# Hybrid decoder step: two page subtractions from GpSimd to VectorE, a later state scaling, four K tiles by column parts

## The chip, the cores and the metric

The kernel runs on all eight NeuronCores of one Trainium2 chip. Each core works on its own 64 prompt tokens and on one of the eight sampled sequences (8 tokens), so 72 tokens a core, and no core waits for another. The metric is the device time in microseconds of the slowest core. PE is TensorE, DVE VectorE, ACT ScalarE, POOL GpSimd and SP SyncE. A semaphore is a counter: an instruction adds one when it is complete, another engine waits for a value.

## What is computed

One decoder layer with two groups of heads. One input projection feeds latent attention (8 heads over a KV latent of width 256, for the sampled tokens 16 cached pages of 128 positions as well) and a Mamba-2 mixer (8 heads, state of 128). The outputs are joined, projected, added to the input, and go through a squared-ReLU MLP. Cut from the reference:

```python
p = jax.nn.softmax(s, axis=-1).astype(c_kv.dtype)
return jnp.einsum('bhqk,bkr->bqhr', p, c_kv)              # attention over the latent
...
return dec[..., None, None] * h + st, h                   # state scaled by its decay, then added to
...
u = jax.nn.relu(jnp.einsum('bld,df->blf', rmsnorm(x, g), w_up))
return jnp.einsum('blf,fd->bld', u * u, w_down)           # "up" and "down" stage, 4096 wide
...
y_prompt = rmsnorm(xp, norm_final)
```

## The kernel before

All products that matter are made in split precision. A float32 operand x is parted into a high part (ACT copies it to the type fp32r) and a low part (x minus the high part, a subtraction on DVE or POOL), and PE adds high x high, low x high and high x low. Each weight tile of 128 x 1024, a "unit", is streamed from memory into one of ten slots, ACT makes its high part `uhi` (`unit_high(j)`), DVE its low part `low` (`low(j)`, in place). Units 0 to 7 are the output projection, 8 to 39 the up stage, 40 to 71 the down stage. One unit alone, number 3 (`POOL_UNIT`), has its low part made by POOL, as POOL's last instruction.

Every engine runs its own list in the order in which it is written in the code; only semaphores connect them. Three places matter here.

**The state scaling.** POOL multiplies two state tensors `hp` and `h0` (`h` in the trace) of 128 x 512 by their decays (L463). In the kernel before it does so after the semaphore `mix_ready`. At that time DVE works on the mixer's output `xc`: four multiply-adds of 72 columns (L1077), the inverse of a softmax sum (L1005, which ACT waits for to normalise the last prompt probabilities, L651, which PE transposes next, L1549), and the gate `xc * z` (L1081), after which DVE adds to the semaphore `gated`. DVE later adds the products of PE to the scaled states (L1097, semaphore `h_ready`); PE needs these before its second score step.

**The cached pages.** PE transposes the 16 pages in pairs and makes the scores of the sampled tokens, in a loop of nine steps that also holds three quarters of the output projection. ACT makes high parts of the pages (`ckvH`), POOL the eight low parts `ckvL` of 128 x 512 (L470, semaphore `ckv_split`), which PE uses only after the softmax, in the loop over pages (L1704 to L1710). When the loop of scores ends, DVE takes the maximum of the second half of the scores (L1139, `smax_ready`), PE transposes it (L1687), DVE reduces it (L1141) and spreads it on a diagonal `dgm` (L1142), PE sums that over partitions (L1690), and DVE and ACT make the exponentials from it. Around these few PE instructions stand 24 products for the prompt, `prompt_latent` (L1675 to L1677): nine ahead of L1687, three between L1687 and L1690, twelve behind.

**The end.** The down stage has 32 K tiles (k = 0 to 31, units 40 to 71). For each, PE makes the left and the right half of the 1024 output columns in banks 2 and 3, three products of 512 columns each (L1357, L1358, L1361). `LAST` is 30: for the last two K tiles the left halves come first, and the right half follows in two quarters of 256 columns in banks 0 and 1 (L1811 to L1813). DVE adds the residual to each finished part (L1182: right half up to `LAST`, left half, first quarter, second quarter), ACT squares it with a sum (L793), and the final norm follows:

```python
for q in range(2):
    dve.wait_ge(sem("half_done"), 3 + q)
    scaled_residual(slice(HD + 256 * q, HD + 256 * q + 256), bank(q)[0:NO, 0:256]).then_inc(sem("res_ready"), 1)
    if q == 0:
        dve.wait_ge(sem("res_squared"), 4)
        link(dve.tensor_tensor(small[0:NO, 23:24], small[0:NO, 20:21], small[0:NO, 21:22], ALU.add))
        dve.tensor_scalar(small[0:NO, 27:28], small[0:NO, 23:24], 1.0 / D, EPS, ALU.mult, ALU.add
                          ).then_inc(sem("res_summed"), 1)
```

So the second quarter's residual stands in DVE's list behind two small sums (L1249, L1250) that wait until ACT has squared the first quarter.

Of the kernel before, what the change touches and what calls it, by code (L numbers as in the profile page):

```python
# [21 lines left out]
NPG = PAST // PAGE  # L22
# [54 lines left out]


POOL_UNIT = 3
LAST = 30  # L80


def high_buffer(j):

    return j if j < 4 else (0, 1, 4, 5, 2, 3)[(j - 4) % N_HIGH]
# [12 lines left out]
def build(nc, win_d, str_d, x_d, xo_d, xt_d, gf_d, kv_d, kr_d, pt_d, sub_d, h0_d, sc_d, wuq_d, wuk_d, wuv_d, vec_d, con_d,  # L98
          y_o, c_o, kr_o, sp_o, ss_o, cn_o):
    f32, f32r, i32 = mybir.dt.float32, mybir.dt.float32r, mybir.dt.int32  # L100
    ALU, ACT, AX = mybir.AluOpType, mybir.ActivationFunctionType, mybir.AxisListType
    ctx = ExitStack()
    with ctx:
# [4 lines left out]
        def at(name, shape, off, dt=f32):  # L108
            size = 4
            for s in shape[1:]:  # L110
                size *= s
            assert off + size <= room, (name, off + size, room)
            return nc.alloc_sbuf_tensor_at(name, shape, dt, offset=base + off)
# [15 lines left out]
        def sem(name):  # L129
            if name not in made:  # L130
                made[name] = ctx.enter_context(nc.semaphore(name))
            return made[name]
# [13 lines left out]
        def inside(name, shape, dt=f32):  # L146
# [118 lines left out]
        ckv = at("ckv", [P, NPG, CL], c_at)  # L265
        ckvL = at("ckvL", [P, NPG, CL], c_at, f32r)

        ckvH = [at(f"ckvH{i}", [P, 2, CL], o, f32r) for i, o in enumerate(
            [con_o + 4 * C_AM + 2048 * n for n in range(3)] + [rx_o + 14592, pad_o + 6144]
            + [rx_o + 4096 + 2048 * n for n in range(3)])]  # L270
# [12 lines left out]
        def bank(n):  # L283
            return pair[n // 2][:, n % 2, :]
# [21 lines left out]
        def unit(j):  # L306

            b = S_OUT + j
            s = slot_of(b // 2)[0]
            return s, b % 2, sum(slot_of(i)[0] == s for i in range(b // 2 + 1))  # L310
# [77 lines left out]
        def _(pool):  # L388
# [68 lines left out]
            pool.wait_ge(sem("ssm_mm"), 5)  # L457
            pool.tensor_tensor(own, own, wide(pn[0:NO, 4, 64:72], DH), ALU.mult).then_inc(sem("xdd_ready"), 1)

            pool.wait_ge(sem("mix_ready"), 1)  # L460
            for b, h_ in enumerate((hp, h0)):
                hv = h_[:].rearrange("p (h n) -> p h n", h=H)
                pool.tensor_tensor(hv, hv, wide(se[:, 4 * NO + b:4 * NO + 2 * H:2], DH), ALU.mult).then_inc(sem("xdd_ready"), 1)  # L463


            pool.wait_ge(sem("lo_dve"), 1)
            for q in range(NPG // 2):
                pool.wait_ge(sem("att_high"), 5 + q)
                pool.wait_ge(sem("ct_mm"), q + 2)
                pool.tensor_tensor(ckvL[:, 2 * q:2 * q + 2, :], ckv[:, 2 * q:2 * q + 2, :], ckvH[q][:].bitcast(f32),  # L470
                                   ALU.subtract).then_inc(sem("ckv_split"), 1)
# [333 lines left out]
        def _(dve):  # L805
            chain = [0]

            def link(ins):
                chain[0] += 1
                ins.then_inc(sem("dve_chain"), 1)  # L810
                dve.wait_ge(sem("dve_chain"), chain[0])
# [276 lines left out]
            def probabilities_low(t):  # L1088

                dve.wait_ge(sem("pt_mm"), 4)  # L1090
                dve.wait_ge(sem("pt_high"), PT_ORDER.index(t) + 1)
                dve.tensor_tensor(PTmL[:, t, :], bank(t), PTmH[:, t, :].bitcast(f32), ALU.subtract).then_inc(sem("pt_split"), 1)
# [6 lines left out]
            def low(j):  # L1099

                dve.wait_ge(sem("hi_ready"), j + 1)
                s, b, _ = unit(j)
                dve.tensor_tensor(lows[s][:, b, :], slots[s][:, b, :, :].rearrange("p k n -> p (k n)"),  # L1103
                                  uhi[high_buffer(j)][:].bitcast(f32), ALU.subtract).then_inc(sem("lo_dve"), 1)
# [29 lines left out]
            dve.reduce_max(mxs[:, NR:2 * NR], score[:, 0:8, :].rearrange("p t q -> p q t"), AX.X).then_inc(sem("smax_ready"), 1)  # L1134
            probabilities_low(1)
            low(4)

            dve.wait_ge(sem("s_mm"), 8)
            dve.reduce_max(mxs[:, 0:NR], score[:, 8:16, :].rearrange("p t q -> p q t"), AX.X).then_inc(sem("smax_ready"), 1)  # L1139
# [39 lines left out]
            def scaled_residual(cols, out):  # L1179

                own = xt[:, cols]
                return dve.scalar_tensor_tensor(own, out, small[0:NO, 24:25], own, ALU.mult, ALU.add)  # L1182
# [56 lines left out]
            dve.wait_ge(sem("scale_ready"), 1)  # L1239
            dve.wait_ge(sem("blocks_done"), S_DOWN + LAST)  # L1240
            link(scaled_residual(slice(HD, D), bank(3)[0:NO, :]))
# [19 lines left out]
        def _(pe):  # L1261
# [77 lines left out]
            def weights(j, cols):  # L1339
                s, b, _ = unit(j)  # L1340
                return uhi[high_buffer(j)][:, cols], lows[s][:, b, cols]
# [10 lines left out]
            def product(j, n, aH, aL, out, start=False, stop=False, done=False, half_done=False, x_low=0):  # L1352

                if n == 0:
                    low_made(j)
                wH, wL = weights(j, of_half(n))
                pe.matmul(out, aH, wH, start=start, stop=False)  # L1357
                pe.matmul(out, aH, wL, start=False, stop=False)  # L1358
                if x_low:
                    pe.wait_ge(sem("x2_split"), x_low)  # L1360
                m = pe.matmul(out, aL, wH, start=False, stop=stop)  # L1361
                if done:
                    m.then_inc(sem("blocks_done"), 1)
                elif half_done and stop:
                    m.then_inc(sem("half_done"), 1)
# [330 lines left out]
            for t in range(NPG):  # L1696
                pr = pHL[t // 8][:, t % 8, :, :].rearrange("p a q -> p (a q)")
                if t % 8 == 0:
                    pe.wait_ge(sem("att_split"), 7 + t // 8)
                if t % 2 == 0:  # L1700
                    pe.wait_ge(sem("ckv_split"), t // 2 + 1)
                high = ckvH[t // 2][:, t % 2, :]
                if t == 0:
                    pe.matmul(out, pr, high, start=True, stop=False)  # L1704
                pe.matmul(out[0:NR], pr[:, 0:NR], ckvL[:, t, :], start=False, stop=False)
                if t == NPG - 1:
                    pe.wait_ge(sem("s_exp"), 5)
                    pe.matmul(out[0:NR], pS[0:TS, 1024:1088], cnew[:], start=False, stop=False)
                if t:
                    pe.matmul(out, pr, high, start=False, stop=t == NPG - 1)  # L1710
# [82 lines left out]
            def down(k, n):  # L1793
                product(J_DOWN + k, n, hidH[:, k, :], hidL[:, k, :], bank(2 + n)[0:NO, :], start=k == 0,
                        stop=k == (31 if n == 0 else LAST - 1), done=n == 1, half_done=True)

            for k in range(LAST):
                if k % 4 == 0:
# [5 lines left out]
            pe.wait_ge(sem("hid_split"), 8)  # L1804
            for k in range(LAST, 32):
                down(k, 0)
            for q in range(2):
                for k in range(LAST, 32):
                    wH, wL = weights(J_DOWN + k, slice(HD + 256 * q, HD + 256 * q + 256))
                    out = bank(q)[0:NO, 0:256]  # L1810
                    pe.matmul(out, hidH[:, k, :], wH, start=k == LAST, stop=False)  # L1811
                    pe.matmul(out, hidH[:, k, :], wL, start=False, stop=False)
# [134 lines left out]
```

## Time and profile before

| | |
|---|---|
| three runs | 261.79, 262.20 and 263.27 us, median 262.2 |
| profiled execution, its own time | 262.94 us |
| its spans, first to last instruction | 257.7 (core 1) to 260.7 us (core 3) |
| PE busy on core 3 | 248.7 us, 95% of the span |
| DVE, ACT, POOL busy | 208.5, 166.4, 37.6 us |
| memory traffic | 55.55 MB read, 217 GB/s over the span |

The profile is of core 3, the slowest. The three timed runs spread over 0.6%. Busy time alone does not say what the kernel waits for: a matmul counts as busy longer than the distance to the next one, and an instruction that is held up counts as busy as well. So the rows below are mostly single instructions with start and duration, and the granted TensorE clock of stretches (1.00 is 2.4 GHz, 0.50 is 1.2 GHz).

### The profile page before, as it was taken

What the parts mean: (1) busy time and instruction counts of PE and PEld (TensorE: products, weight loads), DVE (VectorE), ACT (ScalarE), POOL (GpSimd) and SP (SyncE); (2) the same over time, 40 slices, a digit from 0 to 9 for tenths busy, and PEclk for the clock granted to TensorE, in tenths of its full rate; (3) what the DMA queues carried; (4) which work ended last, traced back from release to release, by engine and by line L of the source; (5) the groups of instructions that cost most, each with busy time, mean ns of one, the idle gap of its engine ahead of it and who ended that gap; (6) DMA issues with size and microseconds to landing.
All of it is one profiled execution on the core that took longest, in us unless ns stands there. A gap on an engine that the chain in (4) does not pass through costs nothing.

```text
span 260.7 us, 4044 instructions; the slowest of 8 cores (257.7 to 260.7 us)
## 1 busy us (share of the span) xinstructions
PE 248.7 (95%) x1550; PEld 193.2 (74%) x1550; DVE 208.5 (80%) x309; ACT 166.4 (64%) x252; POOL 37.6 (14%) x61
## 2 busy tenths in 40 slices
PE   7999999999999999989997999999999999999990
PEld 3499999899999989858986776666666666666660
DVE  0496779999998494775977776999999999988833
ACT  2595395914442536847873647869888889777603
POOL 3004013110100126040299000000000000000000
PEclk9999999999999999995999799999999999999996
DMA  4969993952300099999537012999999999996001
GB/s 108 294 233 353 302 316 157 300 146 70 106 0 3 3 285 305 338 328 351 211 117 285 3 38 74 339 300 321 328 349 354 332 344 347 343 334 241 0 0 45
DMA packets 10533, 56.74 MB, mean 218 GB/s; under 512 B 2122, under 2 KB 2122, under 8 KB 5074
## 3 DMA queue, kind: packets, MB, share of 16 engines
q1 hardware_dynamic: 9142, 52.72, 60.7%
q0 software_dynamic: 224, 2.36, 2.9%
q10 hardware_dynamic: 1148, 1.41, 1.7%
q8 instruction: 12, 0.20, 0.3%
q14 instruction: 7, 0.06, 0.1%
HBM read 55.55 MB, written 0.93 MB: 217 GB/s over the span
## 4 chain that ended last, share of the span: by engine, by line
PE 84%; DVE 12%; issue 2%; ACT 1%; POOL 0%; DVEq 0%; ACTq 0%; POOLq 0%
PE pair L1357 12%; PE pair L1358 12%; PE pair L1361 12%; PE pair L1274 11%; PE pair L1412 4%; PE pair L1336 3%; PE pair L1385 2%; PE pair L1646 2%; PE pair L1624 2%; PE pair L1542 1%; DVE wlo L827 1%; DVE rk L943 1%; DVE cacc L905 1%; PE pair L1374 1%; PE pair L1286 1%
## 5 line engine op out<-in xcount | busy, mean ns | idle before, releaser
L1103 DVE TENSOR_TENSOR low<-slot,uhi 128x1024 fp32r<-128x1024 f32 x71 | 87.2, 1253 | 3.9 <-ACT uhi L512 3.6
L512 ACT ACTIVATE uhi<-slot 128x1024 fp32r<-128x1024 f32 x72 | 74.8, 1055 | 10.8 <-PE pair L1361 10.0
L1274 PE MATMUL pair<-xh,whi 128*128 128x260 f32 x128 | 37.3, 291 | 0.0
L1274 PE MATMUL pair<-xh,wlo 128*128 128x260 f32 x128 | 36.2, 282 | 0.0
L1274 PE MATMUL pair<-xl,whi 128*128 128x260 f32 x128 | 36.1, 282 | 0.0
L1357 PE MATMUL pair<-uhi,xg2H 128*72 128x512 f32 x64 | 25.9, 405 | 0.0
L1358 PE MATMUL pair<-low,xg2H 128*72 128x512 f32 x64 | 25.3, 395 | 0.0
L1361 PE MATMUL pair<-uhi,xg2L 128*72 128x512 f32 x64 | 25.2, 393 | 0.0
L1357 PE MATMUL pair<-uhi,hidH 128*72 128x512 f32 x62 | 24.6, 396 | 0.0
L1361 PE MATMUL pair<-uhi,hidL 128*72 128x512 f32 x62 | 24.4, 393 | 0.0
L1358 PE MATMUL pair<-low,hidH 128*72 128x512 f32 x62 | 24.3, 393 | 0.0
L1274 PEld LDWEIGHTS pair<-xh,whi 128*128 128x128 f32 x128 | 24.1, 188 | 0.3
L1274 PEld LDWEIGHTS pair<-xl,whi 128*128 128x128 f32 x128 | 24.1, 188 | 0.0
L1274 PEld LDWEIGHTS pair<-xh,wlo 128*128 128x128 f32 x128 | 24.1, 188 | 0.0
L470 POOL TENSOR_TENSOR ckvL<-ckv,ckvH 128x512 fp32r<-128x512 f32 x8 | 12.9, 1652 | 12.4 <-PE pair L1624 12.4
L1361 PEld LDWEIGHTS pair<-uhi,xg2L 128*72 128x72 f32 x64 | 9.1, 142 | 5.8
L1361 PEld LDWEIGHTS pair<-uhi,hidL 128*72 128x72 f32 x62 | 8.8, 142 | 5.6
L1357 PEld LDWEIGHTS pair<-uhi,hidH 128*72 128x72 f32 x62 | 8.8, 141 | 5.4
L1357 PEld LDWEIGHTS pair<-uhi,xg2H 128*72 128x72 f32 x64 | 9.1, 142 | 5.0
L1358 PEld LDWEIGHTS pair<-low,hidH 128*72 128x72 f32 x62 | 8.8, 141 | 5.1
L1358 PEld LDWEIGHTS pair<-low,xg2H 128*72 128x72 f32 x64 | 9.1, 142 | 3.9
L1412 PE MATMUL pair<-pack,mean_d 128*128 128x512 f32 x16 | 10.1, 799 | 1.6 <-POOL pad L398 1.6
(352 smaller groups left out, 517.3 us busy)
## 6 DMA issues: line engine op xcount, KB each, us to landing
slot<-in_str SPq DMA_DIRECT2D x40, 1024.0 KB, 12.0
wraw<-in_win SPq DMA_DIRECT2D x8, 512.0 KB, 8.2
xw<-in_x SPq DMA_DIRECT2D x4, 520.0 KB, 9.7
wuq<-in_wuq SPq DMA_DIRECT2D x1, 1152.0 KB, 14.9
con<-in_con SPq DMA_DIRECT2D x1, 524.0 KB
wuk<-in_wuk SPq DMA_DIRECT2D x1, 512.0 KB, 11.2
wuv<-in_wuv SPq DMA_DIRECT2D x1, 512.0 KB, 5.4
slot<-in_str SPq DMA_DIRECT2D x1, 512.0 KB, 13.0
```

The costliest lines, as they stand in the source:

```text
L470: pool.tensor_tensor(ckvL[:, 2 * q:2 * q + 2, :], ckv[:, 2 * q:2 * q + 2, :], ckvH[q][:].bitcast(f32), ALU.subtract).then_inc(sem("ckv_spl ...
L512: act.activation(uhi[high_buffer(j)][:], slots[s][:, b, :, :].rearrange("p k n -> p (k n)"), ACT.Copy).then_inc(sem("hi_ready"), 1)
L1103: dve.tensor_tensor(lows[s][:, b, :], slots[s][:, b, :, :].rearrange("p k n -> p (k n)"), uhi[high_buffer(j)][:].bitcast(f32), ALU.subtrac ...
L1274: m = pe.matmul(pair[u][:, h, 0:HALF], a[g % 3][:, k, :], b[:, k, h * HALF:(h + 1) * HALF], start=k == 0 and q == 0, stop=k == KT - 1 and ...
L1336: m = pe.matmul(out, slots[s][:, b % 2, k, :], rhs(k), start=start and n == 0, stop=stop and n == KT - 1)
L1357: pe.matmul(out, aH, wH, start=start, stop=False)
L1358: pe.matmul(out, aH, wL, start=False, stop=False)
L1361: m = pe.matmul(out, aL, wH, start=False, stop=stop)
L1385: m = pe.matmul(bank(0)[:, NO * a:NO * a + NO], slots[s][:, b % 2, k, :], xg[:, k, 3:NC_OWN], start=k == 0, stop=k == KT - 1)
L1412: pe.matmul(bank(7), mean_d[:], pack[:, 0:512], start=True, stop=True)
L1624: m = pe.transpose(bank(6 + q % 2)[:, P * j:P * j + P], src, ident)
L1646: m = pe.matmul(bank(4 + t // 8)[:, NR * (t % 8):NR * (t % 8) + NR], CTr[(q - 1) % 4][:, CL * (t % 2) + P * k:CL * (t % 2) + P * k + P], q ...
```

## The change

Three edits. POOL's scaling of the two states waits for `gated` in place of `mix_ready`, so it stands behind the multiply-adds and the gate of DVE. The low parts of the last two page pairs (q = 6 and 7) go from POOL's list to DVE's, between `low(4)` and the maximum of the second half of the scores, with a semaphore of their own. `LAST` becomes 28: the last four K tiles have their left halves first, and then the right half in two quarters.

```diff
-LAST = 30
+LAST = 28
...
-            pool.wait_ge(sem("mix_ready"), 1)
+            pool.wait_ge(sem("gated"), 1)
             for b, h_ in enumerate((hp, h0)):
...
             pool.wait_ge(sem("lo_dve"), 1)
-            for q in range(NPG // 2):
+            for q in range(NPG // 2 - 2):
                 pool.wait_ge(sem("att_high"), 5 + q)
...
             probabilities_low(1)
             low(4)
+            for q in (6, 7):
+                dve.wait_ge(sem("att_high"), 5 + q)
+                dve.wait_ge(sem("ct_mm"), q + 2)
+                dve.tensor_tensor(ckvL[:, 2 * q:2 * q + 2, :], ckv[:, 2 * q:2 * q + 2, :], ckvH[q][:].bitcast(f32),
+                                  ALU.subtract).then_inc(sem("last_pages_split"), 1)
 
             dve.wait_ge(sem("s_mm"), 8)
...
                 if t % 2 == 0:
-                    pe.wait_ge(sem("ckv_split"), t // 2 + 1)
+                    if t < 12:
+                        pe.wait_ge(sem("ckv_split"), t // 2 + 1)
+                    else:
+                        pe.wait_ge(sem("last_pages_split"), t // 2 - 5)
```

On POOL, in the list from the state scaling to its end (`-` before, `+` changed; the names in brackets are the semaphores waited for, `low_196` is the low part of unit 3):

```order
-L463 TENSOR_TENSOR hp<-hp,se 128x512 [waits mix_ready]
+L463 TENSOR_TENSOR hp<-hp,se 128x512 [waits gated]
 L463 TENSOR_TENSOR h_73<-h_73,se 128x512
...
 L470 TENSOR_TENSOR ckvL<-ckv,ckvH_173 128x512 [waits ct_mm,att_high]
-L470 TENSOR_TENSOR ckvL<-ckv,ckvH_174 128x512 [waits ct_mm,att_high]
-L470 TENSOR_TENSOR ckvL<-ckv,ckvH_175 128x512 [waits ct_mm,att_high]
 L476 TENSOR_TENSOR low_196<-slot_186,uhi_134 128x1024 [waits hi_ready]
```

The unit's low part now follows the sixth page pair directly, two instructions earlier. On DVE, behind `low(4)` (`low_196` again, the other half of the same slot):

```order
 L1103 TENSOR_TENSOR low_196<-slot_186,uhi_131 128x1024
-L1139 TENSOR_REDUCE mxs<-pair 128x64
-L1141 TENSOR_REDUCE small<-pair 64x1
-L1142 TENSOR_SCALAR dgm<-con,small 64x64
...
+L1140 TENSOR_TENSOR ckvL<-ckv,ckvH_174 128x512
+L1140 TENSOR_TENSOR ckvL<-ckv,ckvH_175 128x512
+L1144 TENSOR_REDUCE mxs<-pair 128x64
+L1146 TENSOR_REDUCE small<-pair 64x1
+L1147 TENSOR_SCALAR dgm<-con,small 64x64
```

The two subtractions stand ahead of the maximum (L1139, now L1144) and of `dgm` (L1142, now L1147). On PE, the end of its list, from the last product of 512 columns, before:

```order
1115 L1361 MATMUL pair<-uhi_132,hidL 72x512
1116 L1811 MATMUL pair<-uhi_131,hidH 72x256
1117 L1812 MATMUL pair<-low_194,hidH 72x256
1118 L1813 MATMUL pair<-uhi_131,hidL 72x256
1119 L1811 MATMUL pair<-uhi_132,hidH 72x256
1120 L1812 MATMUL pair<-low_192,hidH 72x256
1121 L1813 MATMUL pair<-uhi_132,hidL 72x256
```

and now:

```order
1109 L1366 MATMUL pair<-uhi_132,hidL 72x512
1110 L1819 MATMUL pair<-uhi_133,hidH 72x256
1111 L1820 MATMUL pair<-low_198,hidH 72x256
1112 L1821 MATMUL pair<-uhi_133,hidL 72x256
1113 L1819 MATMUL pair<-uhi_134,hidH 72x256
1114 L1820 MATMUL pair<-low_194,hidH 72x256
1115 L1821 MATMUL pair<-uhi_134,hidL 72x256
1116 L1819 MATMUL pair<-uhi_131,hidH 72x256
1117 L1820 MATMUL pair<-low_194,hidH 72x256
1118 L1821 MATMUL pair<-uhi_131,hidL 72x256
1119 L1819 MATMUL pair<-uhi_132,hidH 72x256
1120 L1820 MATMUL pair<-low_192,hidH 72x256
1121 L1821 MATMUL pair<-uhi_132,hidL 72x256
```

A quarter was six products of 256 columns and is twelve; the second quarter follows in the same way in both.

## Rows read from the trace of the kernel before

**Rows 1.** The page: the chain that ended last, by engine.
```profile
PE 84%; DVE 12%; issue 2%; ACT 1%; POOL 0%; DVEq 0%; ACTq 0%; POOLq 0%
```

**Rows 2.** Spans of the cores and mean granted clock.
```profile
core 0: 259.0 us, clock 0.988
...
core 3: 260.7 us, clock 0.973
```

**Rows 3.** Timeline, 114 to 118 us: start, duration, engine, line [idle before, releaser].
```profile
114.28 2.18 PE L1593 MATMUL pair<-xnat,bnat 64*128 64x256 f32 x8 [0.24 <-POOL xnat L458]
...
115.24 1.04 POOL L463 TENSOR_TENSOR h<-h,se 128x512 f32<-128x512 f32 x1
...
116.69 0.44 DVE L1081 TENSOR_TENSOR xc<-xc,z 128x288 f32<-128x288 f32 x1
116.81 0.72 ACT L651 ACTIVATE Pm<-Pm,small 128x512 f32<-128x512 f32 x1 [1.82 <-DVE small L1005]
...
117.58 1.75 PE L1549 MATMUL pair<-con,Pm 128*128 128x128 f32 x7 [1.12 <-ACT Pm L651]
```

**Rows 4.** Instructions of L1077 and of L1142: core 0, then core 3.
```profile
L1077 DVE SCALAR_TENSOR_TENSOR xc<-xc,vec,ysm x4: 281/685/1082, 114.2 to 116.4; 128x72 f32<-128x72 f32 x4
L1142 DVE TENSOR_SCALAR dgm<-con,small x1: 2100/2100/2100, 140.2 to 140.2; 64x64 f32<-64x64 f32 x1
...
L1077 DVE SCALAR_TENSOR_TENSOR xc<-xc,vec,ysm x4: 282/684/1080, 114.1 to 116.3; 128x72 f32<-128x72 f32 x4
L1142 DVE TENSOR_SCALAR dgm<-con,small x1: 2095/2095/2095, 141.9 to 141.9; 64x64 f32<-64x64 f32 x1
```

**Rows 5.** Busy times by stretch, core 3; PEclk is third from the right.
```profile
116.50:117.00 0.50, 0.00 (x0) 0.00 (x0) 0.47 (x3) 0.20 (x1) 0.00 (x0) 0.76 1.08 360
...
123.00:124.00 1.00, 1.00 (x5) 0.74 (x4) 1.00 (x3) 1.00 (x3) 0.00 (x0) 0.71 1.03 369
```

**Rows 6.** Timeline, 136 to 144 us, of POOL, DVE and PE.
```profile
136.83 1.29 POOL L470 TENSOR_TENSOR ckvL<-ckv,ckvH 128x512 fp32r<-128x512 f32 x1
137.06 2.14 DVE L1103 TENSOR_TENSOR low<-slot,uhi 128x1024 fp32r<-128x1024 f32 x1
138.07 2.28 POOL L470 TENSOR_TENSOR ckvL<-ckv,ckvH 128x512 fp32r<-128x512 f32 x1
139.12 0.68 DVE L1139 TENSOR_REDUCE mxs<-pair 128x64 f32<-128x512 f32 x1
...
141.08 0.27 PE L1687 MATMUL pair<-con,mxs 128*64 128x128 f32 x1
...
141.39 0.42 DVE L1141 TENSOR_REDUCE small<-pair 64x1 f32<-64x264 f32 x1 [1.59 <-PE pair L1687]
...
141.56 2.34 POOL L476 TENSOR_TENSOR low<-slot,uhi 128x1024 fp32r<-128x1024 f32 x1
141.85 2.10 DVE L1142 TENSOR_SCALAR dgm<-con,small 64x64 f32<-64x64 f32 x1
144.00 0.66 PE L1690 MATMUL pair<-dgm,ones 64*128 64x64 f32 x2 [1.95 <-DVE dgm L1142]
```

**Rows 7.** Chain of waits in order of time: two of the `prompt_latent` products.
```profile
145.81 0.43 PE pair L1677
...
148.01 0.23 PE pair L1677
```

**Rows 8.** Timeline, 246 to 256 us: the last low part and the end.
```profile
246.91 1.23 DVE L1103 TENSOR_TENSOR low<-slot,uhi 128x1024 fp32r<-128x1024 f32 x1 [0.17 <-ACT uhi L512]
...
253.79 0.28 PE L1813 MATMUL pair<-uhi,hidL 128*72 128x256 f32 x1
...
254.18 0.40 ACT L793 ACTIVATE sq<-xt 72x256 f32<-72x256 f32 x1
254.49 0.19 ACT L793 ACTIVATION_READ_ACCUMULATOR sq<-xt 72x1 f32 x1
...
254.97 0.47 DVE L1182 SCALAR_TENSOR_TENSOR xt<-pair,small,xt 72x256 f32<-72x256 f32 x1
```

## The prediction

> **What bounds the kernel now.** I began with the page. The chain that ended last is PE for 84% and DVE for 12% [rows 1], so the time is PE's own work plus a few places where PE, or the end of the kernel, waits for DVE. Next I listed the cores: core 3 sets the time, its clock is lower on average than that of core 0 [rows 2], so what happens on a late and slow core counts, not on a mean one. Then I looked in the timeline for the waits near the three edits. There are three of them, and in the first two a DVE instruction takes several times what its size asks for.
>
> First, 114 to 118 us. PE ends its state products at 114.28 + 2.18 = 116.46 and starts the next transposes at 117.58, a wait of 1.12 us for ACT, which itself waited 1.82 us for DVE [rows 3]. DVE is late because of L1077: four like multiply-adds, of which the shortest takes 0.28 us and the longest 1.08 [rows 4]. POOL's second state scaling runs in that time, from 115.24 to 116.28, and the last multiply-add starts at 116.3, right behind it [rows 3, 4].
>
> Second, 137 to 144 us. `low(4)` is issued at 137.06, while POOL's sixth page pair runs until 138.12, and ends at 139.20. POOL's next one is issued at 138.07 and takes 2.28 us in place of 1.29, so it started its work about 1.0 us late, at 139.07, when `low(4)` was done. And `dgm`, 64 columns, takes 2.10 us: POOL's low part of unit 3 runs from 141.56 to 143.90 and `dgm` ends at 143.95. PE waits 1.95 us for it [rows 6]. So POOL and DVE instructions with two operands in SBUF shut each other out for a whole instruction, and the one that waits gets its turn when the other is done, ahead of the other's next (the multiply-adds show the same: no two of the slow ones get past a waiting POOL). The Trainium skill says the same in "SBUF — State Buffer", section "Who interferes with whom": an exclusive lock on a shared port pair, whoever issues first has it for the whole instruction, and a VectorE instruction with at most one SBUF input stays out of it. The trace agrees, with the 2.10 and 1.08 us.
>
> Third, the end. PE's last product ends at 253.79 + 0.28 = 254.07, but the residual on it starts at 254.97, 0.90 us later, since two small sums ahead of it wait for ACT, done at 254.49 + 0.19 = 254.68 [rows 8].
>
> **Edit 1, the state scaling behind `gated`.** POOL is now quiet during L1077, so the four take at most 4 x 0.28 us: the last starts by 114.1 + 0.84 = 114.94 instead of 116.3. ACT started 0.5 us after that start (116.81), so now at 115.45, and with 0.72 us is done at 116.2, before PE's 116.46. PE's wait of 1.12 us goes, and no more than that, as PE is then busy: **-1.12 us**. The lower bound of the gain is 0 (what comes behind could be held by something else), the upper 1.4 (116.3 less 114.94). What is late in its place: the gate moves with the multiply-adds to 115.35, done at 115.8 [rows 3], and POOL's two scalings of 1.04 us end at 117.9. DVE's second addition then takes about as long as the reduction of 512 columns, 0.68 us [rows 6], until 118.6. PE is in its transposes until 116.46 + 1.75 = 118.2 and has the mean products and three sets of page transposes to do before it wants the sums, so nothing waits. The DVE instructions beside the scalings read PSUM and at most one SBUF operand; L1139, of that kind, took 0.68 us beside a busy POOL [rows 6], so POOL does not hold them up.
>
> **Edit 2, two page pairs to DVE.** POOL is rid of 2 x 1.28 us and comes to unit 3 earlier, at 138.07. Does `dgm` profit? Follow the turns: POOL issues the low part of unit 3 at 138.07, waits for `low(4)`, has its turn at 139.07, runs 2.34 us to 141.41. DVE issues the first of its two new subtractions at 139.12 and is shut out until 141.41. They take about 0.65 us each (a little below the 0.68 of a like sized reduction), so until 142.65; then the maximum, 0.68 us, until 143.3, where it was done at 139.80 before. PE is ready for L1687 at 141.08 and now waits until 143.3, 2.2 us. From L1687 to L1141 are 0.31 us, from there to `dgm` 0.46, so `dgm` is issued at 144.1, now free; for its 64 columns I estimate 0.15 us, between the 0.05 us by which it outlasted POOL and L1141's 0.42 for 264 columns; L1690 at 144.3 instead of 144.00 [rows 6]. The wait of 1.95 us has turned into one of 2.2 us at the neighbouring instruction: **+0.3 us**. The three products between L1687 and L1690 (0.7 us) fit in. This is the term that speaks against the change, and its lower bound is a gain: if DVE's subtractions get past POOL, they are done by 140.5, the maximum by 141.2, `dgm` is issued at 142.0 and waits for POOL until 142.9, PE goes on at 143.0: -1.0 us. The upper bound is +0.9: the three products at the lower clock, 0.43 in place of 0.23 us each [rows 7], add 0.6. I take +0.3, as both turns in rows 6 went to the one that waited. That PE needs the two low parts later, at the end of the loop over pages, costs nothing in either case.
>
> **Edit 3, four K tiles by parts.** Twelve products of 512 columns that were made as such or as pairs become pairs of 256: only 6 more are split, and two of 256 take the 0.23 us of one of 512 within 0.01 [rows 7, 8], so +0.03 us. The first quarter is now complete 12 x 0.118 = 1.42 us before PE's end instead of 0.71. Behind it come the residual (0.47), ACT's square (0.40) and sum (0.19), and 0.29 us from 254.68 to 254.97 for the two small sums, with handing over some 1.45 us [rows 8]. They end with PE, at 254.1, so the last residual starts at 254.17 + 0.03 and not at 254.97: **-0.77 us**, bounds -0.4 (the chain slips behind something) and -0.9 (all of the wait). The rest of the end follows unchanged. The left half of k = 31 is wanted earlier, 24 quarter products and 3 others before the end, at 250.6; its low part is done at 246.91 + 1.23 = 248.14 [rows 8], 2.4 us of cover. If that were gone, each microsecond of lateness would cost one.
>
> **Sum.** -1.12 + 0.3 - 0.77 = -1.6 us. From the profiled execution, 262.94 us of which 260.7 are core 3's span [rows 2], that gives 261.3. This execution lies 0.74 above the median of the three runs, 262.2, so the comparable number is **260.6 us**, -0.6%. A measurement of this kernel can tell about 0.5% (1.3 us, so below 260.9) from no change; the forecast lies just beyond that.
>
> **The rivals.**
> A, DVE goes first (12%): the subtractions get in ahead of POOL. For it: DVE's issue at 139.12 and POOL's start at 139.07 are close. Against: both turns seen. Edit 2 then gives -1.0, the total -2.9: 259.3.
> B, the clock stays up (18%). On core 3 it falls near 116.8 and comes back near 123.6 [rows 5]; from L1077 to L1142 that core needs 27.8 us and core 0, with its higher mean clock, 26.0 [rows 2, 4]. Without the wait of 1.12 us the clock may not fall on the late cores: -1.8 more, 258.8. Against: it fell 0.3 us after that wait began, so what came before it seems to weigh more. "TensorE: Matmul & The Clock Gate", Part 1, of the Trainium skill, has the rate follow PE's recent activity, which speaks for B.
> C, edit 1 is lost behind (10%): another engine holds the score loop at its old time. ACT's list is as full there as PE's. Then -0.5: 261.7.
> D, edit 2 at its upper bound (5%): -1.0 in sum, 261.2.
> E, slower (5%): the wait at L1687 comes in one piece of 2.2 us, and the lower clock, which now ends before 148.01, lasts on through the page loop and the projection, which are dense PE work. A product costs 0.43 in place of 0.23 there, 0.46 us for each microsecond at the lower rate [rows 7]. It decides from 3.5 us more of it; as long as the first stretch, 6.8 us, it costs 3.1: 262.2 + 1.5 = 263.7.
>
> **How the numbers follow.** The forecast, with its own range of 260.0 to 261.4, has 50%. About 7 in 10 of that lie below 260.9: 0.35, with A and B 0.65 faster. The rest of it, C and D make 0.29, E and what I have not seen 0.06. The range reaches from B's 258.8 to a little beyond C, 258.8 to 262.0, and leaves out the sums of A and B and all of E.
>
> **What would show it.** Right: L1077 with no instruction above 0.3 us; PE without a wait before L1549; POOL's unit 3 low part directly behind `low(4)`; the first new subtraction of about 2.9 us (mostly shut out) and `dgm` of 0.15; PE waiting some 2.2 us at L1687 and not at L1690; the last residual within 0.15 us of PE's last product. Wrong: a first subtraction of 0.7 us (A), a clock of 1.00 throughout 117 to 123 us on the slowest core (B), a new wait in the score loop (C), a lower clock beyond 148 us (E). The edits are small against the spread of the cores, 3 us, which the phase of the clock makes; that is what would most easily make the forecast wrong.

## The result, and the profile after

Five runs of each kernel on one chip gave a median of 259.43 us for the changed kernel (259.00 to 261.23) and 262.63 us for the kernel before. The ratio is 0.9889, with a 95% interval of 0.9856 to 0.9921: faster by 1.1%, 2.9 us, where 1.6 us were forecast. Executions in which a die ran some per cent longer at a lower clock are left out of every ratio and every mean below. The profiled execution took 260.26 us. From its list of cores, the fastest and the slowest:

```profile
core 2: 254.2 us, clock 0.999
...
core 5: 258.5 us, clock 0.983
```

Before, the best clock was 0.988 and the slowest core stood at 0.973 [rows 2]. Now some cores run at full clock nearly throughout. The page's chain that ended last has PE for 83% and DVE for 11%, as before within a point [rows 1]:

```profile
PE 83%; DVE 11%; issue 2%; ACT 1%; POOL 1%; ACTq 0%; DVEq 0%; POOLq 0%
```

**First place.** Timeline of core 5, the slowest, 114 to 118 us (start, duration, engine, line; in brackets the idle time before and what ended it). It answers to [rows 3, 4]:

```profile
114.06 0.91 DVE L1077 SCALAR_TENSOR_TENSOR xc<-xc,vec,ysm 128x72 f32<-128x72 f32 x4
114.26 2.18 PE L1598 MATMUL pair<-xnat,bnat 64*128 64x256 f32 x8 [0.24 <-POOL xnat L458]
...
115.08 0.44 DVE L1081 TENSOR_TENSOR xc<-xc,z 128x288 f32<-128x288 f32 x1
115.20 0.72 ACT L651 ACTIVATE Pm<-Pm,small 128x512 f32<-128x512 f32 x1 [0.23 <-DVE small L1005]
...
115.60 1.05 POOL L463 TENSOR_TENSOR hp<-hp,se 128x512 f32<-128x512 f32 x1 [1.40 <-DVE xc L1081]
...
116.37 1.76 PE L1554 MATMUL pair<-con,Pm 128*128 128x128 f32 x7
```

The four multiply-adds take 0.91 us together, POOL starts behind them, ACT is done at 115.92, and PE goes from L1598 to L1554 without a wait. The line of the four instructions by itself (shortest, median, longest in ns) shows that none was held up:

```profile
L1077 DVE SCALAR_TENSOR_TENSOR xc<-xc,vec,ysm x4: 287/289/295, 114.1 to 114.7; 128x72 f32<-128x72 f32 x4
```

**Second place.** Timeline of core 5, 135 to 143 us, which answers to [rows 6]:

```profile
135.33 2.15 DVE L1103 TENSOR_TENSOR low<-slot,uhi 128x1024 fp32r<-128x1024 f32 x1
...
136.35 3.38 POOL L476 TENSOR_TENSOR low<-slot,uhi 128x1024 fp32r<-128x1024 f32 x1
...
137.40 3.48 DVE L1140 TENSOR_TENSOR ckvL<-ckv,ckvH 128x512 fp32r<-128x512 f32 x2
...
139.14 0.39 PE L1682 MATMUL pair<-PTmL,c_tokH 128*128 128x512 f32 x1
140.81 0.68 DVE L1144 TENSOR_REDUCE mxs<-pair 128x64 f32<-128x512 f32 x1
...
141.54 0.30 PE L1692 MATMUL pair<-con,mxs 128*64 128x128 f32 x1 [2.01 <-DVE mxs L1144]
...
141.87 0.42 DVE L1146 TENSOR_REDUCE small<-pair 64x1 f32<-64x264 f32 x1 [0.39 <-PE pair L1692]
...
142.33 0.25 DVE L1147 TENSOR_SCALAR dgm<-con,small 64x64 f32<-64x64 f32 x1
142.63 0.43 PE L1695 MATMUL pair<-dgm,ones 64*128 64x64 f32 x2
```

POOL issues unit 3 at 136.35 and needs 3.38 us, as it waits for `low(4)` until 137.48. DVE issues its two subtractions at 137.40, and POOL is done at 139.73. The two take 3.48 us together; the second alone lasts 0.68, so the first was shut out for over 2 us. The maximum is late, and PE waits 2.01 us at L1692 (L1687 before) for it; `dgm`, 2.10 us before, takes 0.25, and PE waits no longer for that.

**The end.** Timeline of core 5, 252 to 254 us, which answers to [rows 8]:

```profile
252.41 0.28 PE L1821 MATMUL pair<-uhi,hidL 128*72 128x256 f32 x1
...
252.73 0.48 DVE L1187 SCALAR_TENSOR_TENSOR xt<-pair,small,xt 72x256 f32<-72x256 f32 x1
```

PE's last product ends at 252.69, and the last residual starts 0.04 us later, in place of 0.90.

**The clock.** Busy times by stretch of core 5, and then of core 2 (PEclk, the granted clock, is third from the right):

```profile
115.00:116.00 1.00, 1.00 (x5) 0.62 (x4) 0.97 (x4) 0.80 (x2) 0.40 (x1) 1.00 1.01 352
117.00:118.00 1.00, 1.00 (x7) 1.00 (x6) 0.75 (x2) 0.76 (x2) 0.66 (x1) 0.50 0.96 311
119.00:120.00 1.00, 1.00 (x8) 1.00 (x7) 0.56 (x1) 0.22 (x1) 0.00 (x0) 0.61 1.00 336
...
144.00:145.00 1.00, 1.00 (x4) 0.81 (x3) 0.78 (x3) 0.88 (x2) 0.00 (x0) 0.50 0.00 0
```

```profile
117.00:118.00 1.00, 0.87 (x7) 0.57 (x6) 0.60 (x2) 0.94 (x3) 0.00 (x0) 1.00 0.99 328
...
144.00:145.00 1.00, 1.00 (x10) 1.00 (x9) 1.00 (x2) 1.00 (x3) 0.00 (x0) 1.00 0.00 0
```

Core 5 is at 1.2 GHz (0.50) for 3.4 us in sum near each of the first two places; core 2 stays at 2.4 GHz (1.00). Of the eight cores before, six fell near 116 us, five of them for 6.8 us and one for 3.4. Of the eight now, core 5 alone did.

### The profile page after: what moved, and what is told of

Its sections match the earlier page's. It is cut to its first block, busy times and chain, and to the rows that moved or that the text cites. A ratio compares the mean times of both kernels' runs of the same rounds, so it can differ in the third digit from the quotient of the medians.

```text
span 258.5 us, 4055 instructions; the slowest of 8 cores (254.2 to 258.5 us)
## 1 busy us (share of the span) xinstructions
PE 248.0 (96%) x1556; PEld 192.8 (75%) x1556; DVE 208.9 (81%) x311; ACT 166.3 (64%) x252; POOL 35.6 (14%) x59
## 4 chain that ended last, share of the span: by engine, by line
PE 83%; DVE 11%; issue 2%; ACT 1%; POOL 1%; ACTq 0%; DVEq 0%; POOLq 0%
PE pair L1362 12%; PE pair L1366 12%; PE pair L1363 12%; PE pair L1279 11%; PE pair L1417 4%; PE pair L1341 3%; PE pair L1390 2%; PE pair L1651 2%; PE pair L1629 1%; PE pair L1547 1%; DVE ckvL L1140 1%; DVE wlo L827 1%; DVE rk L943 1%; DVE cacc L905 1%; PE pair L1379 1%
## 5 line engine op out<-in xcount | busy, mean ns | idle before, releaser
L1362 PE MATMUL pair<-uhi,hidH 128*72 128x512 f32 x60 | 23.8, 397 | 0.0
L1366 PE MATMUL pair<-uhi,hidL 128*72 128x512 f32 x60 | 23.6, 393 | 0.0
L1363 PE MATMUL pair<-low,hidH 128*72 128x512 f32 x60 | 23.6, 393 | 0.0
L1390 PEld LDWEIGHTS pair<-xg,slot 128*128 128x128 f32 x64 | 10.8, 190 | 1.0
```

The costliest lines, as they stand in the source:

```text
L1390: m = pe.matmul(bank(0)[:, NO * a:NO * a + NO], slots[s][:, b % 2, k, :], xg[:, k, 3:NC_OWN], start=k == 0, stop=k == KT - 1)
```

## Experiments

The ratios are to the kernel before, run in turn with each on the same chip, with 95% intervals. Beside the ratio I give two distances in each core's trace. **A** goes from the first multiply-add of L1077 to the end of `dgm`; it holds edits 1 and 2. **B** goes from there to the end of the span; it holds edit 3. On cores of the kernel before that kept full clock in the stretch, A is 28.1 us and B 115.6. Distances and counts come from one profiled execution of eight cores for each kernel, the ratios from all executions.

| kernel | ratio | A, full clock | B, full clock | low near 116 | low near 142 |
|---|---|---|---|---|---|
| before | 1 | 28.1 | 115.6 | 6 of 8 | 6 of 8 |
| changed | 0.9889 [0.9856, 0.9921] | 27.0 | 114.7 | 1 | 4 |
| edit 1 alone | 0.9929 [0.9899, 0.9959] | 26.6 | 115.5 | 1 | 3 |
| edit 2 alone | 1.0047 [1.0024, 1.0069] | 28.5 | 115.5 to 115.6 | 7 | 6 |
| edit 3 alone | 0.9972 [0.9951, 0.9993] | none kept it | 114.6 to 114.7 | 8 | 5 |
| pages late | 0.9842 [0.9813, 0.9871] | 24.8 | 115.5 | 0 | 0 |
| before, filled | 0.9993 [0.9974, 1.0012] | 28.1 | 115.4 to 115.6 | 4 | 6 |
| changed, unit 3 held | 0.9756 [0.9729, 0.9782] | 24.8 | 114.8 to 115.05 | 1 | 0 |
| before, unit 3 held | 0.9901 [0.9875, 0.9928] | 26.3 | 115.75 | 6 | 0 |
| pages late, lows later | 0.9798 [0.9757, 0.9839] | 24.8 | 115.05 | 1 | 0 |
| edits 1 and 3, unit 3 held | 0.9755 [0.9736, 0.9773] | 24.8 | 114.8 to 115.0 | 1 | 0 |
| changed, filled | 0.9860 [0.9838, 0.9883] | 27.0 | 114.65 to 114.8 | 2 | 0 |

"Low" counts cores of the profiled execution with a stretch at 1.2 GHz there. Two theories were tried. By the first the gain is the waits themselves and nothing else; by the second a removed wait also keeps the clock up, which is rival B.

**Edit 1 alone.**

```diff
-            pool.wait_ge(sem("mix_ready"), 1)
+            pool.wait_ge(sem("gated"), 1)
```

> The kernel before with the first edit alone: GpSimd scales the states behind the gate. Theory 1 (the gain that was larger than forecast is the TensorE clock, which stays up through 116 to 124 us on most cores once TensorE's wait before the transposes is gone): the edit by itself gives -1.1 us for the wait and 0.5 to 1.2 us more on the slowest core, in sum -1.6 to -2.3 us, ratio 0.991 to 0.994; of the eight cores of the profile at most three are at the lower clock between 116 and 122 us, where six were before. Rival (the clock in that profile was chance): -1.1 us, ratio 0.996, and five to seven cores at the lower clock there. In both: no multiply-add of L1077 above 0.3 us.

It took 260.08 us against 262.57, ratio 0.9929. A shrinks by 1.5 us at full clock, and the cores that fall near 116 us go from six to one. `dgm` is still held for 2.1 us on every core. So the wait of 1.12 us is worth more than its length. The fall of the count does not rest on the one profile alone: over all executions the mean granted clock of the cores is 0.988 with this edit and 0.981 before.

**Edit 2 alone.**

```diff
-            for q in range(NPG // 2):
+            for q in range(NPG // 2 - 2):
...
             low(4)
+            for q in (6, 7):
+                dve.wait_ge(sem("att_high"), 5 + q)
+                dve.wait_ge(sem("ct_mm"), q + 2)
...
```

> The kernel before with the second edit alone: the last two page pairs on VectorE. Theory 1 (turns on the shared access, the wait moves from L1690 to the transpose of the maximum): +0.3 us or nothing, ratio 0.999 to 1.003; first subtraction 2.9 us, dgm 0.25 us, TensorE waits about 2 us before the transpose of the maximum. Rival (taking work from GpSimd pays by itself, the surplus of the whole change comes from here): -1 us or more, ratio 0.996 or less. Cores at the lower clock between 116 and 122 us: still about six, as TensorE's wait before the transposes is still there.

It took 263.3 us against 262.57, ratio 1.0047. This edit makes the kernel slower, by a little more than the 0.999 to 1.003 that I expected; at full clock it costs A 0.4 us. Rival A needed it to gain 1.0 us and is out. The timeline of its core 1, 137 to 145 us, shows the new stall of the subtractions and the free `dgm`, as in the changed kernel, and a subtraction of 8 x 64 elements, free as well, that comes up again below:

```profile
137.71 3.49 DVE L1140 TENSOR_TENSOR ckvL<-ckv,ckvH 128x512 fp32r<-128x512 f32 x2
...
142.66 0.25 DVE L1147 TENSOR_SCALAR dgm<-con,small 64x64 f32<-64x64 f32 x1
...
144.55 0.20 DVE L1152 TENSOR_TENSOR pS<-snew,mxs 8x64 f32<-8x64 f32 x1
```

**Edit 3 alone.**

```diff
-LAST = 30
+LAST = 28
```

> The kernel before with the third edit alone: the last four K tiles by column parts. Theory: -0.75 us, ratio 0.997; the last residual starts within 0.1 us of TensorE's last product, 0.9 us before. Rival (the surplus of the whole change comes from the end): -1.5 us or more. Cores at the lower clock between 116 and 124 us: about six, as before.

It took 261.8 us against 262.57, ratio 0.9972, and B shrinks by 0.9 to 1.0 us at full clock. In the timeline of its end (core 7) the residual starts 0.04 us behind PE's last product (252.95 + 0.28 = 253.23):

```profile
252.95 0.28 PE L1813 MATMUL pair<-uhi,hidL 128*72 128x256 f32 x1
...
253.27 0.48 DVE L1182 SCALAR_TENSOR_TENSOR xt<-pair,small,xt 72x256 f32<-72x256 f32 x1
```

The three edits alone add up to -0.5% (-0.7, +0.5 and -0.3), the whole change shows -1.1%, and the difference is just beyond the uncertainty of the four intervals taken together. The mean span of the cores over all executions adds up more closely: against the kernel before on the same chip, 259.0, the three are -2.4, +0.8 and -0.65 us, in sum -2.3, and the whole is about -3 (256.1 against 259.0 to 259.5 on the three chips of these experiments). So of the 1.5 us by which the whole exceeds the sum at the slowest core (2.9 and 1.4), about half lies in how far that core stands from the mean. I take the stretches at 1.2 GHz for the cause of that half, as the edits act together on them (edit 2 was tried alone with the wait near 116 us still there); no run shows it by itself.

**Pages late.** The changed kernel, with its two subtractions behind the last low part of the exponentials instead of ahead of the maximum.

```diff
             low(4)
-            for q in (6, 7):
-                dve.wait_ge(sem("att_high"), 5 + q)
...
             dve.wait_ge(sem("s_mm"), 8)
...
                 dve.tensor_tensor(pHL[h][:, :, 1, :], pS[:, HD * h:HD * h + HD].rearrange("p (t q) -> p t q", q=NR),
                                   pHL[h][:, :, 0, :].bitcast(f32), ALU.subtract).then_inc(sem("att_split"), 1)
 
+            for q in (6, 7):
+                dve.wait_ge(sem("att_high"), 5 + q)
```

> The changed kernel, but VectorE makes the two page subtractions behind the low parts of the probabilities (pHL), after dgm and not ahead of the maximum. Theory (only their place ahead of the maximum makes them wait for GpSimd's unit 3 and hold up the maximum): the maximum is done about 0.7 us after low(4), TensorE waits less than 0.3 us before its transpose and before L1690, the clock does not fall there, and the page loop starts 2 to 3 us earlier against the changed kernel; the time is 2.0 to 3.0 us below it, ratio to the kernel before 0.978 to 0.982. Rival (a wait of the same size shows up next, at the page loop for the two late pairs or for the sums of the exponentials, which are 1.3 us later): within 0.7 us of the changed kernel, ratio 0.986 to 0.991.

Ratio 0.9842, between the two expected ranges. The maximum reads PSUM and isn't shut out. Timeline of its core 1, 134 to 139 us:

```profile
134.92 3.37 POOL L476 TENSOR_TENSOR low<-slot,uhi 128x1024 fp32r<-128x1024 f32 x1
...
135.96 0.68 DVE L1139 TENSOR_REDUCE mxs<-pair 128x64 f32<-128x512 f32 x1
...
138.71 0.25 DVE L1142 TENSOR_SCALAR dgm<-con,small 64x64 f32<-64x64 f32 x1
```

POOL is done at 138.29, before `dgm` is issued, and both waits are gone: A is 2.2 us shorter than in the changed kernel. But B is 0.8 longer. The same core at 147 to 149 us:

```profile
147.15 1.22 DVE L1103 TENSOR_TENSOR low<-slot,uhi 128x1024 fp32r<-128x1024 f32 x1
148.28 0.16 DVE L1167 RECIPROCAL small<-pair 128x1 f32<-128x1 f32 x1
...
148.48 0.47 ACT L741 ACTIVATE seq_o<-pair,small 128x256 f32<-128x256 f32 x1 [2.54 <-DVE small L1167]
...
149.01 0.66 PE L1727 MATMUL pair<-fold,seq_o 128*128 128x64 f32 x4 [0.58 <-ACT seq_o L741]
```

DVE's work behind the subtractions is later by their time. `low(5)` stands ahead of the reciprocal and now ends late, and ACT and then PE wait for that reciprocal. Two cores fell to 1.2 GHz there, at 148.0 and 149.8 us.

**Before, filled.** The kernel before, with five 128 x 128 products of constants into bank 6, whose result nothing reads, in the wait of 1.12 us.

```diff
             m.then_inc(sem("h_mm"), 1)
 
+            for _ in range(5):
+                pe.matmul(bank(6)[:, 0:P], mean_d[:], mean_g[:], start=True, stop=True)
             pe.wait_ge(sem("p_norm"), 4)
```

> The kernel before, with five products of 128x128 constants into an unused bank in TensorE's list ahead of its wait for the last normalised probabilities (116.5 us). The wait for VectorE and GpSimd stays as it is, but TensorE is busy in it; nothing is computed from these products. Theory 1 (TensorE's pause of 1.1 us there decides whether its clock falls): at most three of eight cores are at the lower clock between 115 and 124 us, where six of eight were before, and the time is 0.5 to 1.5 us lower, ratio 0.994 to 0.998. Rival (what falls is decided by the products around it, or by chance): five to seven cores at the lower clock, ratio 0.999 to 1.003.

Ratio 0.9993: the time is the rival's, and the count of cores lies between the two expectations. Cores at 1.2 GHz near 116 us went from six to four, and from up to 6.8 us to 3.4 on each, but the slowest core gained nothing. (The mean clock over all executions rose from 0.980 to 0.985, and the mean span fell by 0.5 us.) The timeline of its core 4 and two stretches at the fall show why (the trace counts each of the five products twice, hence x10):

```profile
115.35 2.27 PE L1598 MATMUL pair<-mean_g,mean_d 128*128 128x128 f32 x10
115.76 0.72 ACT L651 ACTIVATE Pm<-Pm,small 128x512 f32<-128x512 f32 x1 [1.82 <-DVE small L1005]
```

```profile
115.00:115.50 0.50, 0.50 (x3) 0.17 (x3) 0.50 (x2) 0.00 (x0) 0.23 (x1) 1.00 1.05 377
115.50:116.00 0.50, 0.50 (x4) 0.50 (x5) 0.47 (x4) 0.24 (x1) 0.00 (x0) 0.64 0.88 328
```

Here the clock fell, at 115.6 us, within 0.3 us of the filler's start, and the filler itself then ran at the low rate and ended at 117.62, 1.1 us behind ACT's end at 116.48. Filling a wait isn't the same as removing it.

**Changed, unit 3 held.** POOL's last instruction waits until `dgm` is done.

```diff
+            pool.wait_ge(sem("sdiag_ready"), 1)
             pool.wait_ge(sem("hi_ready"), POOL_UNIT + 1)
             s, b, _ = unit(POOL_UNIT)
```

> The changed kernel, with GpSimd's low part of unit 3 held until dgm is made. Theory (VectorE's first new subtraction took 2.9 us only because GpSimd's unit had the access): both subtractions take below 0.75 us, the maximum is done 2.2 us earlier, TensorE waits less than 0.4 us before its transpose; about 2 us earlier at dgm, and 1.3 to 2.5 us less time than the changed kernel, ratio to before 0.979 to 0.984. Rival (the subtractions are slow for another reason, or the unit then holds up the subtractions of pHL by as much): first subtraction above 2 us, or one of pHL above 1.5 us, ratio 0.986 to 0.991.

Ratio 0.9756, median 255.83 us, a larger gain than the 0.979 to 0.984 expected. Timeline of its core 7, 136 to 141 us:

```profile
136.00 1.28 DVE L1141 TENSOR_TENSOR ckvL<-ckv,ckvH 128x512 fp32r<-128x512 f32 x2
...
137.20 0.68 DVE L1145 TENSOR_REDUCE mxs<-pair 128x64 f32<-128x512 f32 x1
...
137.74 0.39 PE L1683 MATMUL pair<-PTmL,c_tokH 128*128 128x512 f32 x1
137.97 0.27 PE L1693 MATMUL pair<-con,mxs 128*64 128x128 f32 x1
...
138.74 0.25 DVE L1148 TENSOR_SCALAR dgm<-con,small 64x64 f32<-64x64 f32 x1
...
139.06 2.40 POOL L477 TENSOR_TENSOR low<-slot,uhi 128x1024 fp32r<-128x1024 f32 x1 [4.07 <-DVE dgm L1148]
...
140.38 1.17 DVE L1153 TENSOR_TENSOR pS<-snew,mxs 8x64 f32<-8x64 f32 x1
```

The two subtractions take 1.28 us in place of 3.48, PE has no wait at either instruction, and no core falls near 142 us. B gives back about 0.3. The 8 x 64 subtraction, 0.20 us with edit 2 alone, is now shut out by POOL for 1 us; that this makes the 0.3 is likely but not shown.

**Before, unit 3 held.** The same line added to the kernel before, without the three edits.

> The kernel before, with that one wait added: GpSimd's low part of unit 3 only after dgm. All eight page pairs stay on GpSimd. Theory (the 1.95 us that TensorE waited for dgm were the turn of that one instruction, and the page pairs need not be moved): dgm takes 0.25 us, TensorE waits below 0.3 us for it, 1.3 to 2.5 us less than before, ratio 0.990 to 0.995. Rival (GpSimd is late as a whole, and the wait comes back at the page loop or at unit 3): ratio 0.997 or more.

Ratio 0.9901: that line alone is worth about as much as the three edits. A shrinks by 1.9 us, as `dgm` is free, and the cores near 142 us go from six to none. Near 116 us, where the wait of 1.12 us is still there, six still fall.

**Pages late, lows later.** The kernel with the pages late, its `low(5)` and `low(6)` each one step later.

```diff
-            low(5)
             dve.wait_ge(sem("seq_mm"), 3)
             dve.reciprocal(small[:, 17:18], bank(7)[:, MX_AT + NR:MX_AT + NR + 1]).then_inc(sem("olat_dve"), 1)
-
-            low(6)
+            low(5)
...
+            low(6)
             low(7)
```

> The changed kernel with the page subtractions late, as in e4, and in addition VectorE's low parts of units 5 and 6 behind the inverse of the sum and behind the copy of the sampled tokens' latent. Theory (in e4 0.9 us of the 2.2 us won at dgm were given back, since the inverse of the sum stood behind low(5), which had become 1.3 us later): the time from the end of dgm to the last instruction is 114.7 us on cores with the full clock, as in the changed kernel, instead of 115.5, and the ratio to before is 0.978 to 0.983, 0.5 to 1.0 us below e4. Rival (that time went to something else): 115.3 us or more, ratio as e4, 0.984.

Ratio 0.9798, and B goes from 115.5 to 115.05, where I had expected 114.7. So about half of what the late pages gave back was the place of these two low parts; the other half is not explained. The ratios of the two kernels were taken on different chips and their intervals overlap.

**Edits 1 and 3, unit 3 held.** All pages stay on POOL, as before the change. Cut from the edit against the changed kernel:

```diff
-            for q in range(NPG // 2 - 2):
+            for q in range(NPG // 2):
...
+            pool.wait_ge(sem("sdiag_ready"), 1)
             pool.wait_ge(sem("hi_ready"), POOL_UNIT + 1)
```

> The kernel before with the first and the third edit and with GpSimd's unit 3 held until dgm is made (as in e7); all eight page pairs stay on GpSimd. Theory (moving the pages gives nothing by itself, the order of unit 3 and dgm does): as e6, ratio 0.974 to 0.979, 24.8 us from the first multiply-add to the end of dgm. Rival (GpSimd needs the relief, and its unit 3 or its last pairs now come late for the page loop): ratio 0.981 or more.

Ratio 0.9755, against 0.9756 with the pages on DVE: with unit 3 held, edit 2 is worth nothing within the 0.2% to 0.3% that these intervals leave. Timeline of its core 4, 140 to 141 us, where `dgm` is free and POOL's unit follows it:

```profile
140.39 0.25 DVE L1143 TENSOR_SCALAR dgm<-con,small 64x64 f32<-64x64 f32 x1
...
140.72 2.40 POOL L477 TENSOR_TENSOR low<-slot,uhi 128x1024 fp32r<-128x1024 f32 x1 [0.60 <-DVE dgm L1143]
```

**Changed, filled.** The changed kernel with nine products of constants in its wait of 2.01 us.

```diff
+            for _ in range(9):
+                pe.matmul(bank(6)[:, 0:P], mean_d[:], mean_g[:], start=True, stop=True)
             pe.wait_ge(sem("smax_ready"), 2)
```

> The changed kernel with nine products of 128x128 constants into an unused bank ahead of TensorE's wait for the maximum (the 2 us wait at L1692); nothing is computed from them. Theory (about three of eight cores go to the lower clock for 3.4 us after that wait, at 1.1 us each, because TensorE pauses there): at most one of eight cores at the lower clock between 138 and 150 us, the mean span of the cores 0.2 to 0.6 us lower, ratio 0.986 to 0.989 where the changed kernel has 0.989. Rival (as at the first place in e5, work of this kind only halves it, and the slowest core stays as slow): three or more cores, ratio 0.988 to 0.991.

Ratio 0.9860, median 259.32 us against 259.43 for the changed kernel in its own comparison: the intervals of the ratios overlap, so no gain at the slowest core is shown. Yet near 142 us no core fell, where four had. The filler filled the wait exactly (core 6, each of the nine products counted twice):

```profile
139.27 0.39 PE L1682 MATMUL pair<-PTmL,c_tokH 128*128 128x512 f32 x1
139.50 2.17 PE L1692 MATMUL pair<-mean_g,mean_d 128*128 128x128 f32 x18
141.67 0.30 PE L1694 MATMUL pair<-con,mxs 128*64 128x128 f32 x1
```

Over all executions the mean span of the cores is 255.71 us with it and 256.12 without. These come from separate comparisons, so 0.4 us is a hint and no more.

## Why the forecast held in sign and was too small

The measured 259.43 us lies below the 260.0 to 261.4 that I gave the forecast, and within the wider range, which reached down to 258.8 only for rival B. So it was not the working of the forecast alone that held: one term was mis-sized, and a rival at 18% came true in part.

**The turns** came as forecast. POOL's unit 3 waited for `low(4)`, the first subtraction waited for POOL, `dgm` went free. Edit 2's +0.3 measured +0.4 (A, 27.0 less 26.6). Two numbers were off: `dgm` takes 0.25 us, not 0.15, and PE waited 2.01 and not 2.2. By the Trainium skill, "SBUF — State Buffer", section "Who interferes with whom", the maximum stays out of the lock because it reads PSUM; the trace of the late pages agrees, with 0.68 us beside a working POOL. My prediction put that rule too widely. The section excepts the modes in which DVE uses both ports, which a `tensor_scalar` such as `dgm` can enter; the 2.10 us show that `dgm` was shut out, and no run shows in which mode it was.

**Edit 1's term was mis-sized: -1.12 forecast, -1.5 measured** at full clock. The step that failed is "PE's wait of 1.12 us goes, and no more than that, as PE is then busy": PE was not busy throughout, a second wait behind it shrank too. I had read it on core 3, which ran at 1.2 GHz there, so that PE's slow transposes hid what ACT brought late (that core has no second wait). On core 0 of the kernel before, at full clock, PE waits a second time, for ACT's list behind L651:

```profile
117.68 0.98 PE L1549 MATMUL pair<-con,Pm 128*128 128x128 f32 x7 [1.12 <-ACT Pm L651]
...
120.38 1.06 PE L1624 MATMUL pair<-con,ckv 128*128 128x128 f32 x8 [0.43 <-ACT ysm L680]
```

On core 2 of the changed kernel, also at full clock, the same two steps are:

```profile
116.56 0.60 PE L1629 MATMUL pair<-con,ckr 128*128 128x128 f32 x4
117.29 1.22 PE L1629 MATMUL pair<-con,ckv 128*128 128x128 f32 x8
```

The second wait shrank from 0.43 to 0.13 us (117.29 less 117.16). With the 1.12 that makes 1.42 of the 1.5. The 1.5 itself does not hang on one core: the full-clock cores of the kernel before are two, at 28.14 us both, and those of edit 1 alone seven, at 26.6.

**Edit 3's term: -0.77 forecast, -0.9 to -1.0 measured.** I let the last residual start 0.10 us behind PE's end and added 0.03 for the split products. It starts 0.04 behind, which gives -0.86. The small rest is not explained.

**The path alone** thus gives -1.5 + 0.4 - 0.95 = about -2.0 us.

**Rival B, the clock, came on top,** and I had given it 18%. Near 116 us, on a core that fell, A is 1.0 us longer for 3.4 us at the low rate and 1.75 for 6.8 (before: 29.1 and 29.9 against 28.1). Six cores of eight fell before: (5 x 1.75 + 1.0) / 8 = 1.2 us a core. Now one does: 1.5 / 8 = 0.2. Near 142 us little changed (6 x 1.1 / 8 = 0.8 before; three at about 1.1 and one with 6.8 us at 2.4 make 0.7 now). So the clock gives about -1.1, and with -2.0 that is -3.1. The mean span over all executions fell by 3.05 us, from 259.17 (50 of them, on the three chips of the experiments) to 256.12 (5). The slowest core gained 2.9. The sign that I had named for B, a clock of 1.00 on the slowest core, was not there: core 5, the slowest, is the one that still fell, though for 3.4 us where five cores before had 6.8.

My argument against B was that the clock "fell 0.3 us after that wait began, so what came before it seems to weigh more". The filler shows this to be half right: the cause lies in part before the wait, since with the wait filled four cores still fell. But over all profiles, those with the wait show 27 of 32 cores at the low rate near 116 us, those without it 7 of 56, and none of the 7 for more than 3.4 us. That the wait matters is shown. The times of the falls part the two as well: in the 7 without the wait and the 4 with it filled, the clock fell 2.3 to 2.6 us after the first multiply-add, which is about where the wait begins (2.4 us after it, by [rows 3, 4]); with the wait there, it fell 2.5 to 5.2 us after it. That speaks for two kinds of fall, one from what PE did before the wait, which these kernels leave as it was, and one in the wait or behind it. What in the earlier work brings the first kind about stays open. "TensorE: Matmul & The Clock Gate", Part 1, of the Trainium skill, lets the rate follow PE's recent activity; the 27 of 32 against 7 of 56 agree.

**Rival C** (edit 1 lost behind) is out with -0.7% for edit 1 alone, **D** (edit 2 at its upper bound of +0.9) is not seen at full clock, where A grew by 0.4. But alone, with the wait near 116 us still there, the edit's ratio is worth 1.2 us (0.6 to 1.8), so at the slowest core it cost at least 0.6, and my bound of 0.9 lies within that. The mean granted clock over all executions was 0.978 with it, against 0.981 before, so the clock is the likely rest; it is not shown. **E**, a lower clock that lasts beyond 148 us, was on no core of the changed kernel. Its longest stretch near 142 us, 6.8 us on core 4, ran from 138.4 to 145.2 us and made B 117.0. With edit 2 alone one core met the condition (core 1, from 142.8 to 149.6 us, B 118.2). So E is real, but it did not set the whole.

## What to carry to other kernels

When a tiny instruction takes eight times its price, look for the engine that holds what it needs, and move that long instruction behind the small one; here one wait on POOL gave 1.0% by itself, and with edits 1 and 3 it made 2.4% (256.5 us, against 1.1% for the change itself). Moving work to the other engine changed only who waited. Read a removed wait on a core at full clock as well as on the slowest, since a slow PE hides second waits, and price the clock as a term of its own.

## What the runs showed of the hardware

- A small DVE instruction whose operands are all in SBUF was shut out by a POOL subtraction until that ended: 64 columns took 2.10 us beside POOL's unit and 0.25 free, 8 x 64 elements 1.17 and 0.20. The one that waited had its turn ahead of the other's next: POOL's unit took 3.38 us behind `low(4)`, and DVE's two subtractions 3.48 behind that unit, 1.28 free.
- At the two places every stretch at 1.2 GHz summed to 3.4 or 6.8 us. By A and B, 3.4 us cost 0.5 to 1.6 us, by where they fell, and 6.8 us cost 1.7 to 2.7.
- Near 142 us, 30 of 48 cores fell in the six kernels in which PE waits about 2 us there, and none of 40 in the five in which that wait is gone or filled; the kernel with the pages late is the one left out, since its two stand at 148 and 150 us, behind another wait.
